# A decoder layer on eight cores: other orders, a first tile by weight rows, and conv stores issued by SyncE

## What was changed

- **First tile by weight rows.** The gate and val weights come as 16 loads of 128 rows and 1024 columns (512 KB each), the gate's 8 first, then the strips of tile 1, then the val's 8, then the strips of tile 2. GpSimd casts all 16. In tile 0 TensorE runs over the rows: for each row block the 8 gate jobs get one matmul each, all 8 banks open, and then the same for val. All other tiles keep their order. ScalarE, with a function table loaded ahead, has four more buffers for the sigmoids of tile 0.
- **The gate row.** Its bias comes early into `gateb`, and `gate_acc` adds to it; `gate_rows` copies, without a load of its own in tile 4.
- **GpSimd's DMAs** come later: the two loads `vw` in tiles 5 and 6, one `cast` in each tile from tile 2 and one in each group of the second stage. `build_taps` for group 0 moves from tile 4 to tile 2.
- **Conv stores.** SyncE issues them (`store_y`), between its loads of taps and R.
- **Third stage.** The second weight piece goes to a buffer that is free earlier (`SLOT`). Five squares stand after zb 3 and one each after zb 4, 5 and 6 (in tile 0: from zb 6 to u 4); a square waits for one addition fewer. GpSimd's powers stand between the additions. In tile 0 the stat jobs follow u 7.
- **End.** The last four residuals come first; ScalarE and GpSimd finish two strips of the four.

```diff
+def squares_at(i, place):
+    if i == 0:
+        return {6: (0, 1), 7: (2,), 8: (3,), 9: (4,), 10: (5,), 11: (6,), 12: (7,)}.get(place, ())
+    return {3: (0, 1, 2, 3, 4), 4: (5,), 5: (6,), 6: (7,)}.get(place, ())
...
+            def first_tile(kind, cast0):
+                jobs = [None] * 8
+                for kc in range(8):
+                    on.wait_ge("pool_cast", cast0 + kc + 1)
+                    on.wait_ge(*h_ready(0, kc))
+                    for j in range(8):
...
+                        last = pe.matmul(jobs[j][:, :], w[:, kc, (j % 4) * 128:(j % 4) * 128 + 128], h_strip(0, kc),
+                                         start=(kc == 0), stop=(kc == 7))
...
+            first_tile("gate", 0)
+            first_tile("val", 8)
+            for kc in range(8):
+                transposes(1, kc)
...
-            for q in range(4):
-                cast_quarter(0, q)
...
-                        act.dma_start(out=dst, in_=yR[m % 2].ap()).then_inc(sem["st_y%d" % (m % 2)], 16)
...
-            def squares(i):
-                on.wait_ge("ld_y", 16 * (i + 1))
-                for j in range(8):
-                    if j >= 2:
-                        on.wait_ge("pool_s2", 7 * i + j - 1 if j > 2 else 7 * i + 1)
...
+            def squares(i, place):
+                for j in squares_at(i, place):
+                    on.wait_ge("ld_y", 16 * (i + 1))
+                    if j > 2:
+                        on.wait_ge("pool_s2", 7 * i + j - 2)
...
+            for n in range(8):
+                cast_rows(n)
+            rstd(0, 5)
+            rstd(1, 5)
+            cast_rows(8)
...
-                if i > 0:
-                    for u in range(4):
-                        rstd(u, 5)
                 for j in range(1, 8):
+                    if i > 0 and j in (3, 5, 7):
+                        rstd((j - 3) // 2, 5)
                     on.wait_ge("act_sq", 8 * i + j + 1)
...
+                if i > 0:
+                    rstd(3, 5)
...
             for g in range(8):
                 if g + 2 < 8:
                     load_taps(g + 2)
+                store_y(4 * g)
                 if g + 1 < 8:
                     load_R(g + 1, 0)
+                store_y(4 * g + 1)
+                store_y(4 * g + 2)
```

More of the change, by code:

```diff
@@ L51 @@
 STREAM = stream_order()
+SLOT = [(0, 2, 3, 1)[n % 4] for n in range(len(STREAM))]
 STREAM_AT = {p: n for n, p in enumerate(STREAM)}
@@ L70, in pe_order @@
             o += [("mod", 0, 3), ("mod", 0, 4)]
+        if i == 0:
+            o += [("gate", 0, j) for j in range(8)] + [("val", 0, j) for j in range(8)]
+            o += [("tr", 1, k) for k in range(8)]
+            continue
         o += [("gate", i, j) for j in range(4)] + [("val", i, j) for j in range(4)]
@@ L434, in tensor_program @@
                               stop=True).then_inc(sem["pe_stat"], 1)
-                in_proj("u", i, 7, piece(i, "u", 1))
+                for j in range(before, 8):
+                    in_proj("u", i, j, piece(i, "u", 1))
                 for j in range(8):
```

229 lines of the change are left out of this document (123 added, 106 removed).

## The computation

```python
shift, scale, gate = split(c @ w_ada + b_ada)              # one row each of 1024
h = rmsnorm(x, g_pre) * (1 + scale) + shift
p = h @ w_in                                               # 8 blocks of 1024 columns
a = val * sigmoid(glu)                                     # branch A
y = causal_depthwise_conv(a, conv_w, width=31) + conv_b
y_a = (silu(layernorm(y)) * silu(z_a)) @ w_conv_out
v = layernorm(gelu(v))                                     # branch B
s = causal 128x128 mixing of v per head and chunk + b
y_b = (gelu(u) * s * silu(z_b)) @ w_sgu_out
x = x + gate * ((sigmoid(g_a) * y_a + sigmoid(g_b) * y_b) @ w_o)
return rmsnorm(x, g_final)
```

## The kernel as it stood

| | |
|---|---|
| median of 3 runs | 1556.53 us (1553.6 to 1558.72) |
| the profiled execution | 1555.98 us |
| its span, on the slowest core | 1554.2 us (cores 1536.9 to 1554.2) |
| TensorE busy | 1384.0 us, 89% of the span |
| VectorE, ScalarE, GpSimd busy | 770.1, 574.1, 340.8 us |
| DMA | 268.99 MB, mean 173 GB/s |
| TensorE's clock granted on that core | 0.950 of full speed |

### One profiled run, no edit

How to read it: one execution, slowest core, us unless ns; L and a number is a source line. 1 busy time by engine, 2 the same in 40 slices (tenths; PEclk the granted TensorE clock), 3 DMA queues, 4 the chain that set the end, 5 groups by cost and what they waited for, 6 DMA issues and landing times.

```text
span 1554.2 us, 21059 instructions; the slowest of 8 cores (1536.9 to 1554.2 us)
## 1 busy us (share of the span) xinstructions
PE 1384.0 (89%) x6630; PEld 652.4 (42%) x6630; DVE 770.1 (50%) x1300; ACT 574.1 (37%) x900; POOL 340.8 (22%) x307
## 2 busy tenths in 40 slices
PE   5786978999999969979989998997997998999896
PEld 1333534555556424434433443443443443344342
DVE  5234517523555435356366356454545636635645
ACT  0343424437677444234225114314423422511430
POOL 0111104105666122032032022012203203202201
PEclk9798998999999979989999998998998999999898
DMA  9998998585654534553562473355454356247332
GB/s 299 239 193 185 199 201 161 149 175 134 152 135 118 179 119 158 195 190 135 185 248 98 147 261 145 137 201 189 151 190 190 136 185 249 97 147 258 149 137 108
DMA packets 111260, 268.99 MB, mean 173 GB/s; under 512 B 5808, under 2 KB 73776, under 8 KB 93744
## 3 DMA queue, kind: packets, MB, share of 16 engines
q1 hardware_dynamic: 77616, 242.47, 45.0%
q0 software_dynamic: 16640, 16.78, 9.4%
q10 hardware_dynamic: 16896, 8.39, 1.9%
HBM read 248.75 MB, written 50.33 MB: 192 GB/s over the span
## 4 chain that ended last, share of the span: by engine, by line
PE 60%; DVE 10%; DMA 9%; issue 6%; POOL 6%; ACT 5%; SPq 2%; DVEq 0%; POOLq 0%; ACTq 0%
PE ps L291 32%; PE ps L298 7%; PE ps L444 6%; PE ps L397 6%; PE ps L327 5%; DMA sb_gw_f<-w_in 4%; POOL sb_S L1003 4%; DMA sb_gt_f<-b_gate_bc 2%; PE ps L407 2%; DVE sb_S L795 2%; ACT sb_sq L559 2%; DMA scr_a<-sb_aTs 2%; DVE sb_xf L813 1%; PE ps L283 1%; SPq L1021 1%
## 5 line engine op out<-in xcount | busy, mean ns | idle before, releaser
L291 PE MATMUL ps<-sb_hT,sb_wb 128*128 128x512 bf16 x2560 | 604.2, 392 | 63.4 <-ACT sb_sg L570 59.3
L291 PEld LDWEIGHTS ps<-sb_hT,sb_wb 128*128 128x128 bf16 x2560 | 256.5, 101 | 389.8 <-issue 107.9
L913 POOL TENSOR_TENSOR sb_small<-sb_small 128x1 f32<-128x1 f32 x96 | 75.5, 787 | 867.4 <-DVE sb_small L622 763.2
L291 PE MATMUL ps<-sb_hT,sb_gluw 128*128 128x512 bf16 x1024 | 235.2, 389 | 17.4 <-DVE sb_gateb L677 10.0
L291 PEld LDWEIGHTS ps<-sb_hT,sb_gluw 128*128 128x128 bf16 x1024 | 102.2, 100 | 140.6 <-issue 32.1
L785 DVE TENSOR_TENSOR sb_s<-sb_s,sb_sg 128x512 bf16<-128x512 bf16 x128 | 56.9, 466 | 178.8 <-ACT sb_sg L570 135.6
L1008 POOL TENSOR_TENSOR sb_t32a<-sb_ys,sb_meanB 128x512 f32<-128x512 bf16 x64 | 79.7, 1256 | 218.9 <-DVE sb_rstdB L867 191.6
L444 PE MATMUL ps<-sb_s,sb_wb 128*128 128x512 bf16 x512 | 120.9, 379 | 0.0
L298 PE MATMUL ps<-sb_ys,sb_wb 128*128 128x512 bf16 x512 | 120.9, 379 | 0.0
L397 PE MATMUL ps<-sb_wb,sb_hT 128*128 128x512 bf16 x512 | 120.9, 379 | 0.0
L896 DVE TENSOR_TENSOR sb_mbt<-ps,sb_sg 128x512 bf16<-128x512 f32 x64 | 44.3, 692 | 142.9 <-PE ps L298 142.9
(11 more groups left out here) (96 smaller groups left out, 1369.5 us busy)
## 6 DMA issues: line engine op xcount, KB each, us to landing
sb_wb<-scr_w SPq DMA_DIRECT2D x128, 1024.0 KB, 6.4
sb_xn<-x SPq DMA_DIRECT2D x32, 512.0 KB, 19.5
sb_xf<-x SPq DMA_DIRECT2D x32, 512.0 KB, 8.0
out<-sb_xf SPq DMA_DIRECT2D x32, 512.0 KB, 3.6
scr_w<-w_in POOLq DMA_DIRECT2D x10, 1024.0 KB, 32.3
sb_ada<-w_ada SPq DMA_DIRECT2D x8, 1024.0 KB, 20.5
sb_gw_f<-w_in SPq DMA_DIRECT2D x4, 2048.0 KB, 41.2
scr_a<-sb_aTs SPq DMA_DIRECT2D x16, 512.0 KB, 16.5
```

What stands on the lines that cost most here:

```text
L291: last = pe.matmul(b[:, :], w[:, kc, (n % 4) * 128:(n % 4) * 128 + 128], h_strip(i, kc), start=(kc == 0), stop=(kc == 7))
L913: pool.tensor_tensor(out=rstd1[k][:, :], in0=tmp1[k][:, :], in1=neghalf[:, 0:1], op=ALU.pow).then_inc(sem["pool_rstd"], 1)
```

## On the chip

The kernel now needs 6.9% less time.

The changed kernel takes 1452.13 us (median of 4 runs, 1446.7 to 1471.95) beside 1557.62 for the kernel before on the same chip: ratio 0.9313, 95% interval 0.9262 to 0.9364. 1432 was forecast, with a range of 1402 to 1478. The profiled execution took 1447.75 us, its span is 1446.2 on core 5 (before: 1554.2 on core 3).

A forecast was written before the change was run, and what follows sets the result against it. TensorE was taken as the bound, gains being its idle time and low clock removed. The terms 31 + 16 − 1 + 8 + 68 + 2 = 124 us, from 1555.98, gave 1432 us, range 1402 to 1478.

The forecast's parts named there:

- What bounds the kernel: Whole kernel: TensorE is the bound; in late tiles one late power holds additions, squares, silus, TensorE and VectorE in a row.
- First two tiles: First stage, start: row passes and GpSimd's casts remove TensorE's waits, last weight landing at 69; gain 31 us (20 to 36).
- first rival: First two tiles: weights arrive at only 242 GB/s, that term is 20, total 1443 us; chance 0.15.
- The rival of the 512 KB pieces: First two tiles: each 512 KB load pays its landing time alone, that term is 0, total 1463 us; chance 0.05.
- Tiles 2 to 7: First stage: waits for the bias and `aTs` go, the clock rises, builds cost 1.5 in tile 2; gain 16 us (10 to 18.5).
- Second stage: Conv stage: ScalarE no longer issues stores, but late stores delay R; loss of 1 us (+4 to −8).
- The rival on SyncE's order: Second stage: SyncE's one order of stores and loads delays R, +166 us, total 1598; chance 0.04.
- Tile 0: Third stage: TensorE goes on to u 7 and mix, then waits 10.5 before stat; gain 8 us (0 to 17).
- Tiles 1 to 7: Third stage: silus come earlier, so VectorE multiplies 9.7 us earlier per tile; gain 68 us (24 to 94).
- second rival: Third stage, late tiles: GpSimd's additions hold VectorE up, that term is 24, total 1476 us; chance 0.13.
- fourth rival: Third stage, late tiles: no wait left before stat, that term is 94, total 1406 us; chance 0.11.
- End: End of the kernel: two of four finishes leave VectorE's last chain; gain 2 us (0 to 3).

The follow-up runs named there:

- e12: The kernel before the change, with only GpSimd's third-stage powers placed between the additions as in the changed kernel: 1467.55 us, ratio 0.9397.
- e7: The changed kernel, with its 16 loads and GpSimd's casts, but TensorE runs tile 0 job by job instead of by weight rows: 1468.88 us, ratio 0.9395.
- e1: The changed kernel, but ScalarE issues the conv stores itself again instead of SyncE: 1454.10 us, ratio 0.9284.
- e2: The changed kernel, but five of the second stage's eight casts go back to the first stage and the `vw` loads come earlier: 1499.29 us, ratio 0.9546.
- e11: Changed kernel with four conv result buffers, squares together behind zb 3, `vw` a tile earlier, last mix jobs before zb 0, ys before two pieces: 1410.43 us.
- e4: The changed kernel, but in third-stage tiles 1 to 7 ScalarE does all eight squares behind zb 3: 1446.99 us, ratio 0.9248.

## Review

### Why the prediction was right or wrong

The time lies in the range, and in part that is luck: the second stage alone lost 20 us more than its lower end, and the late tiles gave 11 us more than forecast. By its own sign, a second stage longer by more than 8 us, the prediction is wrong there.

**What bounds the kernel: right.** The chain from the late fourth power to the late silus is the cause: e12 takes it away alone and gains 90 us.

**First two tiles: right in size, wrong in its cover.** 31.5 for 31, transposes at 79.36 for 79. But the last weight did not land at 69 us, 10 ahead of need, but at 76.3. TensorE's last pass waited 1.00 us for its cast, and e7's last block came at the same time. The margin of 10 was in truth none; had the pieces come slower still, the first rival would have been the result. The rival of the 512 KB pieces did not come true: they would have lasted to 110. The eight gate loads of 512 KB took 26.0 us each in the median from issue to landing, but several were in flight at once: from 38 to 78 us the DMA engines moved 292 GB/s, between the 242 and the 341 of the earlier trace rows. The Trainium skill (DMA: Bandwidth & Descriptors, section "Bandwidth"), which the prediction named here, wants 1 MiB and more per transfer. This stretch gives no sign that smaller ones lost by it: the 2 MB pieces before came at 242 GB/s, though in shorter rows.

**Tiles 2 to 7: 19.2 for 16, just above the upper bound of 18.5.** The clock gave 4.8 us (busy time 189.70 less 184.94) for the 4, and the 1.5 us for tile 2 did not fall due, though the builds did hold VectorE up. VectorE and GpSimd, each in order of time:

```profile
132.04 12.40 DVE L691 SCALAR_TENSOR_TENSOR sb_gateb<-sb_gt_f,sb_cols,sb_gateb 128x512 f32<-128x512 f32 x4
```
```profile
131.47 12.41 POOL L962 TENSOR_TENSOR sb_toep<-sb_cst,sb_taps 128x1536 bf16<-128x1536 f32 x4
```

Four operations that take 2.73 us elsewhere took 12.40; TensorE had the slack for it (busy 184.94 of 184.94 us). But they did not wait as the addition of the earlier trace rows did. All additions of either kind over the span, shortest, median and longest in ns, now and before:

```profile
L691 DVE SCALAR_TENSOR_TENSOR sb_gateb<-sb_gt_f,sb_cols,sb_gateb x14: 740/744/3286, 90.5 to 165.1; 128x512 f32<-128x512 f32 x14
```
```profile
L684 DVE TENSOR_TENSOR sb_wob<-sb_wo_f,sb_gateb x8: 1215/1218/12222, 244.0 to 340.1; 128x1024 bf16<-128x1024 f32 x8
```

Before, one addition stood through all four builds. Now each of the four got in behind one build (2.78, 3.28, 3.28 and 3.29 us, for 0.74 alone), on all eight cores. So the row that the prediction let decide did not carry over to this operation; why the two differ no run shows. Nor did the later `vw` loads cost anything here: their price fell due at the start of the second stage.

**Second stage: this step failed.** "I take a loss of 1; the ends are all idle time gone, and 1 us per group." It was 28, three and a half times the lower end. I priced who issues the stores and what they queue behind; e1 shows some 4 us of the stage for that and nothing in the time, by the order of store and cast, which I had not looked at. I left out what the change also moves there: eight casts of 1 MB (seven inside the stage) in place of three, and 15.5 us of landing time for the store ahead of R. The earlier trace rows had the sign: three waits in a stage with three casts, 1.7 us each. Seven at that price would have been 12; measured were 26.4 us of ScalarE's waits, as the first store beside a cast now goes out behind it, and 7.0 for R. The rival on SyncE's order put the loss in the right stage, but with the wrong mechanism and, at 166 us, the wrong size.

The Trainium skill (DMA: Bandwidth & Descriptors, section "Queues, rings and completion order") says that each DMA engine takes turns between the queues it has work for, packet by packet. That agrees with both runs: a cast on GpSimd's queue slows a store whichever other queue it is on (e1: 21.4 us of waits), and it stops doing so when the cast has ended (e2: no wait from 455 us on).

**Tile 0: 6.3 for 8, in part by luck.** The wait before stat was 10.31 us for the 10.5 forecast, and ScalarE loaded no extra tables. But `ys` does not wait for the conv's last stores: its load goes out behind the last mix job and stands among the weight pieces (e11). It landed 25.9 us behind zb 0 instead of 22, and the seven additions took 11.6 us instead of 15.3; the two misses cancel. The wait for a weight piece, which was to go, only moved from the second piece to the first: 3.8 us, which the table counts in the second stage.

**Tiles 1 to 7: right in mechanism, 78.9 for 68.** VectorE's restart came 11.75 us behind zb 4 for 11.4 forecast, stat's end 23.1 for 23.7, and the clock of the stretch rose from 0.96 to 0.99. That GpSimd's additions hold VectorE up (second rival) was true of a small operation and cost some 11 us, not 44 (its low bound was added up wrong as well: 9.7 less 6.5 is 3.2, or 22 in all, not 24). e4 shows that without it the fourth rival's 94 comes near: 877.2 − 785.5 = 92. What I credited to the squares' new place belongs to the powers alone.

**End: 0.2 for 2.** The four strips come at the pace of VectorE's residuals, and the last power and finish stay: VectorE's last operation starts 21.4 us behind the last output jobs' start (1441.92 less 1420.48), before 21.7.
